# Attention rows in another order, with their compressed branch, scores and values at other distances, and the projections before them reordered

**Trace summary.** The page is one execution under the profiler, slowest core; times in us unless marked ns, Lnnn a source line. Parts: engine busy times, 40 slices in busy tenths (PEclk is TensorE's granted clock), DMA queues, the critical chain, the costliest instruction groups (busy, mean ns, idle before and its releaser), DMA issues.

```text
span 3464.3 us, 52232 instructions; the slowest of 8 cores (3453.9 to 3464.3 us)
## 1 busy us (share of the span) xinstructions
PE 3162.1 (91%) x18596; PEld 1462.8 (42%) x18596; DVE 1352.4 (39%) x2656; ACT 1120.2 (32%) x1577; POOL 285.2 (8%) x329
## 2 busy tenths in 40 slices
PE   3899998887878999999999999989777799999998
PEld 1344443444433444444444444434333344444443
DVE  2232325464443343323253231536545333531315
ACT  3301015136774233010150101412676622501014
POOL 1000002031100000000010000122100000100001
PEclk8999999889999999999999999979899999999999
DMA  7535265224613213031311213241100222313012
GB/s 173 89 54 101 42 100 165 58 39 81 109 24 107 42 32 67 13 69 19 60 31 25 49 25 61 86 110 31 29 2 2 73 63 46 55 25 61 13 37 98
DMA packets 55960, 204.93 MB, mean 59 GB/s; under 512 B 7392, under 2 KB 13856, under 8 KB 41888
## 3 DMA queue, kind: packets, MB, share of 16 engines
q0 software_dynamic: 18624, 138.11, 22.6%
q1 hardware_dynamic: 37088, 63.48, 5.6%
HBM read 308.21 MB, written 25.17 MB: 96 GB/s over the span
## 4 chain that ended last, share of the span: by engine, by line
PE 79%; DVE 7%; ACT 4%; issue 4%; DMA 4%; SPq 1%; DVEq 1%; POOL 0%; ACTq 0%; POOLq 0%
PE ps L580 34%; PE ps L601 17%; PE ps L858 6%; PE ps L623 4%; PE ps L888 3%; ACT hT L1039 3%; PE ps L788 3%; PE ps L804 2%; PE ps L630 2%; DMA arena<-c_rope 2%; PE ps L872 2%; PE ps L865 2%; PE ps L557 1%; DVE arena L1296 1%; PE ps L691 1%
## 5 line engine op out<-in xcount | busy, mean ns | idle before, releaser
L580 PE MATMUL ps<-nT,arena 128*128 128x512 bf16 x5632 | 1226.5, 380 | 17.9 <-ACT nT L939 11.9
L580 PEld LDWEIGHTS ps<-nT,arena 128*128 128x128 bf16 x5632 | 550.7, 98 | 687.5 <-issue 32.5
L960 ACT ACTIVATE arena<-ps 128x512 f32<-128x512 f32 x352 | 209.2, 597 | 1336.9 <-PE ps L580 1333.2
L1131 DVE TENSOR_TENSOR arena<-arena,ps 128x512 bf16<-128x512 f32 x352 | 241.1, 687 | 961.2 <-PE ps L580 923.4
L601 PE MATMUL ps<-arena 128*128 128x512 bf16 x2816 | 611.7, 379 | 0.0
L1039 ACT ACTIVATE hT<-ps 128x1024 bf16<-128x1024 f32 (+1 forms) x424 | 413.9, 996 | 127.8 <-PE ps L788 79.9
L601 PEld LDWEIGHTS ps<-arena 128*128 128x128 bf16 x2816 | 275.3, 98 | 331.5
L1155 DVE SCALAR_TENSOR_TENSOR hT<-ps,der,hT 128x512 f32<-128x512 f32 x384 | 287.1, 749 | 282.9 <-PE ps L601 282.9
L788 PE MATMUL ps<-hT 128*128 128x512 bf16 x824 | 281.8, 402 | 10.9 <-DVE hT L1286 10.8
L804 PE MATMUL ps<-hT 128*128 128x65 bf16 x3296 | 176.5, 197 | 99.1 <-ACT hT L1039 56.8
L804 PEld LDWEIGHTS ps<-hT 128*128 128x128 bf16 x3296 | 139.5, 100 | 281.0 <-issue 270.5
(11 more groups left out here) (130 smaller groups left out, 2001.3 us busy)
## 6 DMA issues: line engine op xcount, KB each, us to landing
arena<-ffn_w_in POOLq DMA_DIRECT2D x44, 1024.0 KB, 8.7
arena<-ada_w POOLq DMA_DIRECT2D x36, 1024.0 KB, 10.3
arena<-ffn_w_out POOLq DMA_DIRECT2D x8, 2048.0 KB, 20.0
hold<-hT SPq DMA_DIRECT2D x8, 2048.0 KB, 7.5
hT<-hold SPq DMA_DIRECT2D x8, 2048.0 KB, 19.4
arena<-mix_gab POOLq DMA_DIRECT2D x16, 768.0 KB, 7.3
hT<-xT SPq DMA_DIRECT2D x4, 2048.0 KB, 28.3
outT<-hT SPq DMA_DIRECT2D x16, 512.0 KB, 2.8
```

Of the source, the lines that this page charges most:

```text
L580: m = e.matmul(PS(b + a), lhsT=sv[:, kc, a, cc * 128:(cc + 1) * 128], rhs=N_(kc, tb), start=(kc == 0), stop=(kc == 7))
L960: e.activation(out=sab[n % 3], in_=PS(2 * (n % 3)), func=AF.Silu).then_inc(*silu_ok.mark((l, i, c, tb)))
L1131: e.tensor_tensor(out=gbuf[:, c - c0, tb * 512:(tb + 1) * 512], in0=sab[n % 3], in1=PS(2 * (n % 3) + 1), op=ALU.mult).then_inc(*g_ok.mark(k))
```

**Old kernel.**

| | us |
|---|---|
| median of the timed runs | 3490.01 |
| fastest timed run | 3466.71 |
| the profiled execution | 3465.9, span of its slowest core 3464.3 |
| attention, layer 0 (first score to merge) | 757 to 1081 |
| attention, layer 1 | 2436 to 2746 |
| projections, layer 0 | 565 to 757 |
| busy: PE / DVE / ACT | 3162.1 / 1352.4 / 1120.2 |
| mean granted clock of the eight cores | 0.964 to 0.968 |

**Reference program.**

```python
for l in range(DEPTH):                       # 2 layers, S = 2048, D = 1024, D_FF = 2816
    h = h + 0.5 * gate * _swiglu(modulated_rmsnorm(h), w_in, w_out)
    z = modulated_rmsnorm(h) @ mix_w_in[l]   # q, six k/v, gates, u, v, two merge gates
    y_a = _nsa(...)                          # 8 heads of 64, 2 groups
    y_b = _gmlp(...)
    h = h + gate * ((sigmoid(zga) * (y_a @ proj_a) + sigmoid(zgb) * (y_b @ proj_b)) @ w_out)
    h = h + 0.5 * gate * _swiglu(modulated_rmsnorm(h), w_in, w_out)

def _nsa(q, k_cmp, v_cmp, k_sel, v_sel, k_win, v_win, gates, pe, w1, w2):
    def compress(t, j):                      # 127 blocks of 32 tokens, stride 16
        blk = t[:, win_idx] + pe[j]
        return silu(einsum('bnlgd,ldf->bngf', blk, w1[j])) @ w2[j]
    p_c = softmax(masked(q . rope(compress(k_cmp, 0))))
    o_cmp = p_c @ compress(v_cmp, 1)
    imp = sum over heads(p_c) @ overlap      # 32 selection blocks of 64 keys
    imp = where(forced, 1e4, where(valid, imp, -1e4))
    sel = top_k(imp, 16)
    o_sel = softmax over the keys of sel     # causal
    o_win = softmax over the last 512 keys
    return g0 * o_cmp + g1 * o_sel + g2 * o_win
```

**Patch.** The order of attention becomes a list `SLOTS` that TensorE and VectorE follow. At its index i come the scores of step i+2 and the values of step i-1 (before: i+1 and i), with four buffers of probabilities in place of two. The compressed values of a row come 8 steps ahead of its first step (3 where no selection is made), the compressed scores up to 3 steps before those, the selection's transpose 4 steps ahead. Rows follow another order: group 0 begins short and then takes long and short in turn, group 1 takes long and short in turn. Layer 1's modulation matmuls, before eighteen pieces of 32 between rows, become 72 pieces of 8. VectorE gives up the `valid` multiplication and adds the forced values in the first step of the importance sum, and stores the row's first part before the top 16. Gates use Exp, an addition and a reciprocal in place of Sigmoid.

In `front` the convolution of the compressed branch takes 16 taps of 128 rows (two taps stacked, through four small copies inside SBUF) and both groups in one matmul of 254 columns, in place of 32 taps of 64 rows for each group at 127 columns. The rope table is loaded in four parts, the first before the last hidden state store, and four V units come before the last `kc`. The last units are issued after the first three attention slots. The last row's transpose moves behind the first 16 matmuls of the merge.

```diff
-        ROWS = [(g, qt) for g in range(2) for qt in range(16)]
+        ROWS = [(0, qt) for qt in [0, 1, 2, 3, 4, 15, 5, 14, 6, 13, 7, 12, 11, 10, 9, 8]]
+        ROWS += [(1, qt) for n in range(8) for qt in (15 - n, n)]
...
+        PV, QK, ST, FIN = {}, {}, {}, {}
+        late = [ROWS[r][1] >= FIRST_SEL for r in range(32)]
+        ROWS_C = sorted(range(32), key=lambda r: ROW0[r] - (8 if late[r] else 3))
+        for n, r in enumerate(ROWS_C):
+            PV[r] = max(ROW0[r] - (8 if late[r] else 3), PV[ROWS_C[n - 1]] + 1) if n else 0
+            QK[r] = max(PV[r] - 3, PV[ROWS_C[n - 1]]) if n else -1
+            ST[r] = max(ROW0[r] - 4, PV[r] + 3) if late[r] else None
+        for r in range(32):
+            FIN[r] = ROW0[r] + NROW[r] + 3
+        SLOTS = []
+        for i in range(-2, LAST + 3):
+            SLOTS += [("qk", r) for r in range(32) if QK[r] == i]
+            if i + 2 <= LAST:
+                SLOTS.append(("sc", i + 2))
+            if 0 <= i - 1 <= LAST:
+                SLOTS.append(("pv", i - 1))
+            SLOTS += [("fin", r) for r in range(31) if FIN[r] == i]
+            SLOTS += [("cpv", r) for r in range(32) if PV[r] == i]
+            SLOTS += [("st", r) for r in range(32) if ST[r] == i]
...
-        FRONT = [("kc", tb, j) for tb in range(4) for j in range(2)]
+        FRONT = [("kc", tb, j) for tb in range(3) for j in range(2)] + [("V", i) for i in range(4)] + [("kc", 3, 0), ("kc", 3, 1)]
         for n in range(4):
-            FRONT += [("rope", n), ("V", n)]
-        FRONT += [("bt",), ("conv", 0), ("rope", 4), ("comp", 0), ("V", 4), ("conv", 1), ("rope", 5), ("comp", 1), ("V", 5), ("V", 6), ("V", 7)]
+            FRONT += [("rope", n), ("V", 4 + n)]
+        FRONT += [("rope", 4), ("conv", 0), ("V", 8), ("comp", 0), ("rope", 5), ("conv", 1), ("V", 9), ("comp", 1)]
...
+                    if tb == 3:
+                        e.wait_ge(*fo_mm.after((l, 0, 14, 3, 7)))
+                        e.dma_start(out=rope[:, :, 0:512], in_=rope_d[:, :, 0:512]).then_inc(*d_rope[0].mark(l))
...
-                        for ll in range(32):
+                        for ll in range(16):
+                            m = e.matmul(PS(banks[1], 0, 128, 0, 2 * NCMP), lhsT=w1v[:, j, ll, :],
+                                         rhs=cmpX[:, j, :, ll * 129 + 1:ll * 129 + 1 + NCMP], start=(ll == 0), stop=(ll == 15))
...
-                    if i >= 2:
-                        e.wait_ge(*pv_mm.after((l, i - 2)))
+                    if i >= 4:
+                        e.wait_ge(*pv_mm.after((l, i - 4)))
...
-                cmp_qk(0)
-                for b in range(4):
-                    take(b)
-                scores(0)
-                cmp_pv(0)
-                for i, (r, place, tiles) in enumerate(STEPS):
-                    n = NROW[r]
-                    if i < LAST:
-                        scores(i + 1)
-                    if place == 0 and r < 31:
-                        cmp_qk(r + 1)
-                    values_of(i)
-                    if r > 0 and place == min(1, n - 1):
-                        fin(r - 1)
-                    if r < 31 and place == min(2, n - 1):
-                        cmp_pv(r + 1)
-                    if r < 31 and ROWS[r + 1][1] >= FIRST_SEL and place == min(6, n - 2):
-                        sel_t(r + 1)
-                    if place == n - 1 and r >= MOD_ROW and steps:
-                        mod(*steps.pop(0))
-                fin(31)
+                for kind, n in slots:
...
+                    elif kind == "sc":
...
+                        scores(n)
+                    elif kind == "pv":
...
+                        values_of(n)
+                        if steps and n >= MOD0 and (n - MOD0) % 2 == 0:
+                            mod_part(*steps[0])
+                            steps.pop(0)
+                    elif kind == "fin":
+                        fin(l, n)
```

More of the change, by code:

```diff
@@ new lines, in assemble @@
+        N_LEAD = 3
+        MOD0 = 16
+        FRONT = [("kc", tb, j) for tb in range(3) for j in range(2)] + [("V", i) for i in range(4)] + [("kc", 3, 0), ("kc", 3, 1)]
+        for n in range(4):
+            FRONT += [("rope", n), ("V", 4 + n)]
+        FRONT += [("rope", 4), ("conv", 0), ("V", 8), ("comp", 0), ("rope", 5), ("conv", 1), ("V", 9), ("comp", 1)]
+        FRONT += [("rope", 6), ("V", 10), ("rope", 7), ("V", 11)]
+        for n in range(8, 12):
+            FRONT += [("rope", n), ("u", n - 8)]
@@ L311, in assemble @@
         BANKS, turn = {}, 0
         for unit in FRONT:
-            n = {"rope": 2, "conv": 3, "comp": 2}.get(unit[0], 1)
+            n = {"rope": 2, "conv": 2}.get(unit[0], 1)
             BANKS[unit] = [(turn + i) % 6 for i in range(n)]
             turn += n
+        for i, unit in enumerate(REST):
+            BANKS[unit] = [4 + i % 2]
         def rope_unit(n):
@@ L373, in front @@
                 norm(l, 1)
[L374 to L377, removed]
+                e.wait_ge(*d_hout.after((l, 3)))
+                e.dma_start(out=w1v.rearrange("p j l f -> p (j l f)"), in_=w1_d[l]).then_inc(*d_cmpw.mark((l, 1)))
                 e.dma_start(out=w2e[:], in_=w2e_d[l]).then_inc(*d_cmpw.mark((l, 2)))
@@ L422, in select @@
                                     channel_multiplier=-16).then_inc(*csel_ok.mark((l, r)))
[L424 to L430, removed]
+                free = list(range(len(later) - 3))
+                for r in ROWS_C:
+                    while free and MOD0 + 8 * free[0] + 8 < QK[r]:
+                        ring_load(*later[free.pop(0) + 3])
+                    select(r)
+                for n in free:
+                    ring_load(*later[n + 3])
             def merge(l):
@@ L482, in sync_program @@
                                 in_=hT[:, :, tb * 512:(tb + 1) * 512]).then_inc(*d_hout.mark((l, tb)))
-                e.wait_ge(*fo_mm.after((l, 0, 14, 3, 7)))
-                e.dma_start(out=rope, in_=rope_d).then_inc(*d_rope.mark(l))
+                for tb in range(1, 4):
+                    cols = slice(tb * 512, (tb + 1) * 512)
+                    e.dma_start(out=rope[:, :, cols], in_=rope_d[:, :, cols]).then_inc(*d_rope[tb].mark(l))
                 e.wait_ge(*stat_mm.after((l, 1, 3, 7)))
@@ L492, in sync_program @@
                     e.dma_start(out=Kall[64:96, i, :], in_=erows_d).then_inc(*d_er.mark((l, i)))
+                e.wait_ge(*cmp_cp.after((l, 3, 1)))
+                for j in range(2):
+                    e.dma_start(out=cmpX[64:128, j, 0, 0:CW - 1], in_=cmpX[0:64, j, 0, 1:CW]).then_inc(*d_sh.mark((l, j, 0)))
+                    e.dma_start(out=cmpX[0:64, j, 1, 1:CW], in_=cmpX[64:128, j, 1, 0:CW - 1]).then_inc(*d_sh.mark((l, j, 1)))
                 for n in range(12):
@@ L542, in mod @@
                 for fc in range(4):
[L543 to L546, removed]
+                    m = mod_chunk(sv, s * 4 + fc, fc)
                 m.then_inc(*mod_mm.mark((l, s)))
@@ L550, in mod, with mod_chunk, mod_part @@
                     leave(7, mod_ok, (l, 2))
+            def mod_chunk(sv, j, fc):
+                for kc in range(8):
+                    m = e.matmul(PS(7, 0, 128, j, j + 1), lhsT=sv[:, kc, fc * 128:(fc + 1) * 128], rhs=scb[:, kc:kc + 1],
+                                 start=(kc == 0), stop=(kc == 7))
+                return m
+            def mod_part(s, fc):
+                key = ("mod", 1, s)
+                r = filled(key)
+                sv = slot_ap(r).rearrange("p (k f) -> p k f", k=8)
+                if fc == 0:
+                    e.wait_ge(*d_slot[r % 3].after(key))
+                    if s == 0:
+                        take(7)
+                m = mod_chunk(sv, s * 4 + fc, fc)
+                if fc == 3:
+                    m.then_inc(*mod_mm.mark((1, s)))
+                    last_use(key, mod_mm.after((1, s)))
+                    if s == 17:
+                        leave(7, mod_ok, (1, 2))
             def stats(l, sub, tb):
@@ L631, in tokens @@
                     return m
-                for unit in FRONT:
+                for unit in units:
                     kind, banks = unit[0], BANKS[unit]
@@ L738, in front, with fin, attention @@
                         leave(b, yb_ok, (l, tq, "t1"))
-            def attention(l, steps):
+            def fin(l, r):
+                e.wait_ge(*yab_ok.after((l, r)))
+                take(6)
+                for j in range(2):
+                    m = e.transpose(PSB(6, 0, 128, j * 128, (j + 1) * 128), yab[r % 2][:, j * 128:(j + 1) * 128], identb[:])
+                m.then_inc(*yt_mm.mark((l, r)))
+                leave(6, ya_ok, (l, r))
+            def attention(l, slots, steps):
                 def queries(r):
@@ L767, in sel_t @@
                     leave(6, six_ok, (l, "st", r))
[L769 to L775, removed]
                 def scores(i):
@@ L901, in tensor_program @@
             stats(0, 0, 1)
-            rest1 = [[(1, s) for s in range(18)], []]
```

(54 more changed lines are left out.)

201 lines of the change are left out of this document (100 added, 101 removed).

**Effect.** Change in run time: +0.3%.

The changed kernel takes 3483.88 us (median), the kernel before 3471.47 us in the same series: a ratio of 1.003, interval 1.0021 to 1.004. It is slower by 0.3%, where 5% less was forecast. Some timed executions were disturbed; the ratios leave them out, so ratios are compared here and not medians.

What follows compares the result with a forecast made beforehand. Attention was taken as bound by ScalarE at about 230 us once row-end handshakes left the path. From 3467 us, less 116 (attention) and 54 (projections), plus 5 for copies, came 3302; predicted 3305 us, range 3255 to 3365.

Steps and rivals of the forecast that it cites:

- forecast 59 and 57 us shorter: Attention: taking row-end handshakes off the path brings layer 0 to 265 us and layer 1 to 253, saving 59 + 57 us.
- scores two steps ahead keep ScalarE fed, and the selection is ready early: Attention, ends of rows: the change takes selection, read-out and next row's first scores off the path; 59 + 57 us saved.
- floor of 230 us on ScalarE: Attention: ScalarE's 206.7 us of step exponentials, 18.9 us for the compressed branch and a few us of table loads.
- the 265 us that were promised: Attention of layer 0: expected time after the change, from a stretch of 324 us; layer 1, without modulation, 253 us.
- forecast 27 us shorter in each layer: Projections: earlier rope table, cheaper convolution and small waits save 27 us for a layer, 54 in all.
- 8 us less was forecast: Projections, convolution: a quarter of the matmuls at twice the columns saves about 4 us of each half's 7.53 us.
- the rope table's wait of 8.93 us: Projections: TensorE waits 8.93 us for the first rotation, then loses 14 us to the clock; earlier table removes most of both.
- about 5 us may go again for the copies and their waits: Whole kernel: a cost of about 5 us for copies and their waits, added back to the forecast time.
- The way to slower that was named: Attention: importance chain holds bank 6, short rows pack these; 3 us at each of 64 rows, near 3495 us; slower 0.02.

**Why the prediction was wrong.**

**The outcome.** 3305 us was forecast, in 3255 to 3365; the kernel took 3483.9 us, 0.3% more than before. Two causes were each shown by a run, and each cost more than the 13 us that the kernel lost. The first is in the projections: ScalarE's copies with a scattered write ate most of the gain. With the same copies written in order the kernel took 3427.9 us against 3478.7 us, 51 us less (single profiled executions; ratios to the kernel before 0.9901 and 1.003). The second is the main cause of the loss in attention, where most of the forecast's gain was to come from: VectorE's importance and top 16 came to stand where TensorE waits for VectorE. With this chain left out, attention of the changed kernel took 36.6 and 37.8 us less in the two layers, that of the kernel before only 19.5 and 15.8 us less. The difference, 17.1 and 22.0 us, 39 us in all, is the loss of 12.2 and 20.5 us that attention showed and a little more. The means over the eight cores say the same: the chain costs 39 us more than before, and attention lost 30 us.

**Attention, forecast 59 and 57 us shorter, was 12.2 and 20.5 us longer.** (The 57 us were taken from a stretch that ended at 2746 us; to the merge it is 2751.) The step that failed was "scores two steps ahead keep ScalarE fed, and the selection is ready early", with a floor of 230 us on ScalarE. ScalarE was not kept fed: it stood idle 80.3 us ahead of the exponentials of layer 0's steps, and 61.7 us before, mostly for TensorE's scores in both. What the distances did was to free TensorE from ScalarE: its waits for ScalarE fell from 31.6 to 13.6 us and from 25.1 to 19.3 us, and with the distances alone put back attention took 28 and 22 us more. But TensorE takes its queue in order, and where it waits for VectorE the scores behind that wait can't start either. A selection that is "ready early" was built in VectorE's queue ahead of the read-out of a finished row, which the next row's first values wait for. TensorE's waits for VectorE rose from 34.1 to 80.1 us and from 50.3 to 83.2 us. Of this the wait for the read-out rose from 12.1 to 41.2 us in layer 0; it fell to 26.9 us with the chain left out, and stayed at 42.7 us with the distances alone put back. In the stretch of 336.6 us TensorE was busy 242.0 us and idle 94.6 us, 72.6 us before. The forecast treated this idle time as something that ScalarE's floor would absorb, though TensorE's busy time left room for 23 us of waits in the 265 us that were promised. The chain is not all of the miss: even without it the changed attention takes 300.0 and 297.9 us, and not 265 and 253, with 69.9 and 77.3 us of waits left to TensorE. The forecast had no term for these, 26.9 us for the bare read-out among them. Which part of the new order put the chain on TensorE's path is not shown, as no part undone by itself gave the loss back.

**What did not cause it.** Rows in rising order again, all else as changed: attention 345.8 and 335.3 us, no gain. The rows and the places of the compressed branch as before, with the new distances: 370.2 and 364.6 us. The modulation matmuls stand in layer 0's attention only, and layer 1's lost as much. Six of the sixteen chains moved behind the read-out: the wait for the read-out fell from 41.2 to 27.3 us, waits for the one bank of the compressed branch rose, and the kernel was 0.35% slower than the changed one (ratios 1.0065 and 1.003). The two banks of sums used by rows in turn (with the row sums of the probabilities left out): the wait for the read-out went, 63.9 us of waits for VectorE in layer 0 stayed, and the kernel took 15 us less. What counts in these runs is VectorE's work in a chain that TensorE must meet at one of its banks; moving the meeting point gave little. Gates by Exp, the earlier store of the row's first part and the four buffers of probabilities were not undone by themselves.

**The projections, forecast 27 us shorter in each layer, were 5.7 and 8.0 us shorter.** The forecast's gains were of about the right size: with the copies in order the projections took 161.5 and 158.1 us, 31.1 and 33.5 us less than before, 3 to 4 us of it work that moved into attention. The convolution's matmuls fell from 15.1 to 5.1 us in layer 0, where 8 us less was forecast, and the rope table's wait of 8.93 us went. The step that failed was the term "about 5 us may go again for the copies and their waits" in the whole kernel. Each of sixteen copies of 64x512 in a layer took 2.44 us in place of 0.59 us, since neighbouring elements go 258 bytes apart; TensorE waited 22.5 us for them in layer 0, 12.7 us of it in one piece, and another 7.4 us for a rotation that was itself held by transfers queued behind the copies (3.6 us with the copies in order). The clock was 0.91 in place of 0.96. The Trainium skill, page "SBUF — State Buffer", section "Door 1: The DMA port swizzle", says that SBUF has lines of 16 bytes and that each access which crosses into a new line pays a penalty, so that bf16 can be strided for free over 8 elements. By that rule every element here pays, and the trace agrees in direction: at 129 elements of stride the copy took 4.1 times as long.

**The way to slower that was named**, one bank (6) in TensorE's order, held by the importance chain and packed together by short rows between long ones, had the right chain. It had the wrong bank for the greater part, and rows in rising order again gave nothing back. It was given 2% and priced at 3 us for each of 64 rows, 192 us; measured, TensorE's waits for VectorE rose by 79 us over both layers (46.0 + 32.9), and those for ScalarE fell by 24 us. Of the 79 us, 46 are at the banks of the row's sums, for the read-out (12.1 to 41.2 us and 24.5 to 41.4 us). The order of slots in the diff could have raised its chance: in eight of its places the compressed values of a selecting row stand one or two steps ahead of a row's end, and the trace shows seven waits for the read-out of 2.8 to 3.7 us in each layer.

**What to carry to other kernels.**

When the engine that issues in order has nearly as much work as the stretch it is promised, add its waits to its work instead of taking the larger of two floors. Before moving a side branch ahead, write down for each engine what will stand in front of the reads that free a bank: an early result is free only if the queue that makes it is not also the queue that the next row waits for. And price a rearranging copy by its write pattern, with one run of one copy, before giving its engine sixteen of them.

**What the hardware showed that was not expected.**

- ScalarE, 64x512 from PSUM to bf16 in SBUF: 2438 ns with elements 258 bytes apart, 587 to 592 ns in a row. Half the partitions gave no shorter time: 128x512 took 590 ns before.
- A pause of 3.69 us of TensorE was dearer than it looks. The granted clock, in the stretches on both sides of the pause that ends at 926.96 (the same columns as above):

```profile
921.00:923.00 2.00, 1.98 (x31) 1.17 (x28) 0.82 (x4) 1.81 (x3) 0.00 (x0) 1.00 0.96 201
923.00:927.00 4.00, 0.32 (x4) 0.07 (x3) 2.89 (x14) 1.61 (x2) 0.00 (x0) 1.00 0.57 119
927.00:931.00 4.00, 3.49 (x38) 2.12 (x39) 1.13 (x3) 2.04 (x2) 0.00 (x0) 0.57 0.00 0
931.00:935.00 4.00, 3.89 (x52) 2.48 (x53) 0.42 (x1) 2.83 (x4) 0.53 (x1) 1.00 0.37 33
```

  In the 4 us after the pause the mean clock is 0.57, most of it at 1.2 GHz, the lower of the two levels, and the pair of score matmuls takes 1.04 us in place of 0.59 us. The Trainium skill, page "TensorE: Matmul & The Clock Gate", section "What's actually happening", describes the lower clock as the default that activity lifts. By that rule, the trace agrees: the clock stands at 1.00 before the pause and is back at 1.00 in the profile's next stretch, from 931 us, once the engine has been busy.
- With the old places and the new distances, the mean clock in attention was 0.82 although TensorE's waits were hardly longer in total than in the changed kernel with its 0.90 (97.7 against 94.4 us in layer 0): 31 us more of busy time for the same matmuls. No run here tells which pattern of pauses does it.
